# Summing eight gathered rows with two engines: halves of the group, or even and odd slots

### Which function is being tuned?

```python
u = jnp.take(u_tab, eid, axis=0)                                   # 128 rows of 1024 per token
act = jax.nn.gelu(jnp.einsum('chkd,cd->chk', u, hc)) * gate
v = jnp.take(v_tab, eid, axis=0)                                   # 128 rows of 1024 per token
return jnp.einsum('chk,chkd->cd', act, v)
```

### What does the change do?

A group's even slots (0, 2, 4, 6) are summed by VectorE and its odd slots (1, 3, 5, 7) by TensorE, where it was 0 to 3 and 4 to 7. The gathers keep their order, and each waits for the engine that now uses its slot.

```diff
+        DVE_ROWS, PE_ROWS = range(0, GRP, 2), range(1, GRP, 2)
...
-                        pe.wait_ge(vs[BYDVE + i].sem, 16 * (G + 1))
+                        pe.wait_ge(vs[PE_ROWS[i]].sem, 16 * (G + 1))
                         for b in range(2):
                             m = nc.tensor.matmul(ps[:, mixed_banks(t) + b, :], diag[:, s, i, :],
-                                                 gv[:, BYDVE + i, b * 512:(b + 1) * 512], start=first, stop=last)
+                                                 gv[:, PE_ROWS[i], b * 512:(b + 1) * 512], start=first, stop=last)
...
-                            if j < BYDVE:
-                                pool.wait_ge(summed.sem, BYDVE * (G - 1) + j + 1)
+                            if j in DVE_ROWS:
+                                pool.wait_ge(summed.sem, BYDVE * (G - 1) + j // 2 + 1)
                             else:
-                                pool.wait_ge(mixed.sem, BYPE * (G - 1) + j - BYDVE + 1)
+                                pool.wait_ge(mixed.sem, BYPE * (G - 1) + j // 2 + 1)
...
-                                             scale=wgt[:, s, BYDVE + i:BYDVE + i + 1]).then_inc(diagd.sem, 1)
+                                             scale=wgt[:, s, PE_ROWS[i]:PE_ROWS[i] + 1]).then_inc(diagd.sem, 1)
...
-                    for j in range(BYDVE):
+                    for i, j in enumerate(DVE_ROWS):
                         dve.wait_ge(vs[j].sem, 16 * (G + 1))
-                        if n == 0 and j == 0:
+                        if n == 0 and i == 0:
...
-                        dve.wait_ge(summed.sem, BYDVE * G + j + 1)
+                        dve.wait_ge(summed.sem, BYDVE * G + i + 1)
```

### What did one profiled run look like?

The page is one execution under the profiler, slowest core; times in us unless marked ns, Lnnn a source line. Parts: engine busy times, 40 slices in busy tenths (PEclk is TensorE's granted clock), DMA queues, the critical chain, the costliest instruction groups (busy, mean ns, idle before and its releaser), DMA issues. The chain is left out here.

```text
span 4999.0 us, 39872 instructions
## 1 busy us (share of the span) xinstructions
PE 3376.6 (68%) x11700; PEld 2228.4 (45%) x11700; DVE 2682.5 (54%) x5153; ACT 600.2 (12%) x1592; POOL 1813.1 (36%) x1668
## 2 busy tenths in 40 slices
PE   7768985445454554454796343553998798998798
PEld 2344433222232222222575111221886587886587
DVE  0254326888988978663555888765333401333401
ACT  0232011000000000001311000100001200101200
POOL 0052001777777777772400677775000000000000
PEclk9877997766676676766898676776998699997699
DMA  6103413999999999993072899998762142762142
GB/s 225 44 7 100 128 58 125 411 406 384 410 407 366 409 395 388 378 383 146 24 229 91 338 377 369 399 409 337 254 222 79 62 161 90 252 227 79 60 160 101
DMA packets 530476, 1185.73 MB, mean 237 GB/s; under 512 B 31956, under 2 KB 269268, under 8 KB 529526
## 3 DMA queue, kind: packets, MB, share of 16 engines
q0 software_dynamic: 221184, 805.40, 41.2%
q1 hardware_dynamic: 304984, 374.06, 21.8%
q10 hardware_dynamic: 4128, 4.19, 0.2%
HBM read 1174.10 MB, written 9.44 MB: 237 GB/s over the span
## 5 line engine op out<-in xcount | busy, mean ns | idle before, releaser
L1327 PE MATMUL ps<-gv,diag 128*128 128x512 f32 x1536 | 889.2, 744 | 1127.2 <-DMA gv<-in_v_tab,eid 734.0
L1355 POOL DMA_INDIRECT gu<-in_u_tab,eid x768 | 823.5, 1072 | 954.0 <-POOLq L131 720.5
L1449 DVE CUSTOM_DVE_ANT_0 junk<-gu,htok 128x1024 f32<-128x1024 f32 x768 | 940.9, 1225 | 358.9 <-DMA gu<-in_u_tab,eid 333.9
L1327 PEld LDWEIGHTS ps<-gv,diag 128*128 128x128 f32 x1536 | 363.7, 244 | 1638.8 <-issue 1181.4
L1364 POOL DMA_INDIRECT gv<-in_v_tab,eid x768 | 831.6, 1083 | 243.6 <-issue 220.4
L1721 PE MATMUL ps<-hT,wring 128*128 128x256 f32 x2816 | 621.6, 382 | 33.2 <-PEq L131 33.2
L1721 PEld LDWEIGHTS ps<-hT,wring 128*128 128x128 f32 x2816 | 539.8, 192 | 109.1 <-issue 34.7
L1469 DVE SCALAR_TENSOR_TENSOR acc<-gv,wgt,acc 128x1024 f32<-128x1024 f32 x378 | 485.7, 1285 | 18.4 <-DMA gv<-in_v_tab,eid 4.7
L1733 PE MATMUL ps<-hff,wring 128*128 128x256 f32 x1408 | 310.4, 379 | 0.0
L1785 DVE TENSOR_TENSOR hff<-sgf,ps 128x256 f32<-128x256 f32 x88 | 35.5, 419 | 509.1 <-ACT sgf L1759 509.1
L1733 PEld LDWEIGHTS ps<-hff,wring 128*128 128x128 f32 x1408 | 267.6, 190 | 36.3
(11 more groups left out here) (233 smaller groups left out, 3735.0 us busy)
## 6 DMA issues: line engine op xcount, KB each, us to landing
wring<-in_w_mod SPq DMA_DIRECT2D x24, 2048.0 KB, 14.4
lslot<-in_ada_w SPq DMA_DIRECT2D x32, 1536.0 KB, 10.2
wring<-in_ffn_w_gate SPq DMA_DIRECT2D x44, 1024.0 KB, 7.0
wring<-in_ffn_w_up SPq DMA_DIRECT2D x44, 1024.0 KB, 9.2
wring<-in_ffn_w_down SPq DMA_DIRECT2D x44, 1024.0 KB, 5.0
wring<-in_w_in SPq DMA_DIRECT2D x48, 512.0 KB, 5.7
kT<-in_ada_w SPq DMA_DIRECT2D x16, 768.0 KB, 4.3
ktok<-in_ada_w SPq DMA_DIRECT2D x16, 768.0 KB, 4.3
```

Source lines behind the costliest of these rows:

```text
L1327: m = nc.tensor.matmul(ps[:, mixed_banks(t) + b, :], diag[:, s, i, :], gv[:, BYDVE + i, b * 512:(b + 1) * 512], start=first, stop=last)
L1355: nc.gpsimd.indirect_dma_start(gu[:, j, :], None, ub, bass.IndirectOffsetOnAxis(ap=eid[:, t, n * GRP + j:n * GRP + j + 1], axis=0)).then_i ...
L1449: v.tensor_tensor_reduce(out=junk[:], in0=gu[:, j, :], in1=htok[:, t % 2, :], scale=1.0, scalar=0.0, op0=ALU.mult, op1=ALU.add, accum_out= ...
```

### How long did it take before?

| | before |
|---|---|
| median of 3 runs | 4996.4 us (4993.02 to 5003.34) |
| profiled execution | 5000.75 us, span of the profile 4999.0 us |
| granted TensorE clock, mean | 0.801 |
| busy: TensorE / VectorE / ScalarE / GpSimd | 68% / 54% / 12% / 36% of the span |
| u gathers (L1355), 768 | 823.5 us busy, mean 1072 ns |
| v gathers (L1364), 768 | 831.6 us busy, mean 1083 ns |
| VectorE's v sums (L1469), 378 | 485.7 us busy, mean 1285 ns |
| TensorE's v sums (L1327), 1536 | 889.2 us busy, mean 744 ns |

### What did the forecast say?

The prediction took GpSimd's one-after-another issue of row gathers as the bound. Slot waits came out even and VectorE's idle time took the stretch, leaving 2 x 2 = 4 us gained at the stage ends: 4993 us, range 4978 to 5007.

### Faster or slower?

New time over old: 1.0071, so slower.

The changed kernel takes 5038.64 us (median of 9 runs, 5021.43 to 5049.51) against 5002.24 us (10 runs, 4993.02 to 5012.44): the ratio is 1.0071, 95% interval 1.0057 to 1.0086, slower. The profiled execution took 5039.56 us, with a span of 5037.8 us.

What follows compares the result with a forecast made beforehand.

Steps and rivals of the forecast that it cites:

- GpSimd's issue stream bounds the gather stages: Where the change acts, GpSimd issues row gathers one after another; from 2000 to 2125 us this fills 124.9 of 125 us.
- So the sums count only where GpSimd waits for a slot: In the gather stages, sums affect time only through GpSimd's waits for gv slots: 10.7 us for VectorE in 1000 us.
- The sums stretch and VectorE's idle time takes it: In a group, VectorE's 5.25 us of sums stretch by 1 to 2 us, absorbed by its 3.25 us u-row wait.
- Slot 1 comes free about even: After a group where VectorE is late, TensorE frees slot 1 after 2.2 us, against 2 x 1.31 us from VectorE: even.
- strongest counter-case: TensorE, starting slowly after a late group, holds slot 1 for 1 to 3 us longer: 5010 us; slower, chance 0.14.
- The end of each stage: At the end of both gather stages, spread rows let TensorE finish some 2 us sooner: 4 us in all, 0.1%.

### Why was the prediction wrong?

**The main cause.** The forecast was 4993 us, between 4978 and 5007. The kernel became 36 us slower instead (5002.24 to 5038.64 us, ratio 1.0071, 1.0057 to 1.0086), because GpSimd, whose issue stream sets the pace, is held when the issue of a gather starts during a VectorE sum with two inputs in SBUF: the issue then ends 0.81 us after the sum. Four sums in one burst hold one issue for long and then run in step with the stream; with every second row VectorE waits between sums, above all in the last tile of each layer, and each lone sum can hold an issue for up to 1 us. Sums after a wait of their own went from 13 to 142, issues held by sums for over 0.2 us from 103 to 169, and the time in this from 52.9 to 102.3 us in the profiled executions. When every sum took its second input from PSUM, even and odd slots took 4957.05 us and halves 4955.46 us: the difference was gone, with the sums of the even slots as lone as in the changed kernel. When VectorE waited for all four rows first, so that the sums were one burst again with the slots still alternating, the kernel took 4971.44 us; the kernel before took 4995.67 us beside these runs.

**GpSimd's issue stream bounds the gather stages: right.** Before, the 1,534 intervals between issues at 0.935 + 0.30 us each, 219.1 us of longer issues and 9.5 us of waits for slots are 2123.1 us, of the 2130.2 us that the two stages last; in the other five profiled executions the same sum is short by 6 to 7 us. The gap between two issues is nearer 0.305 us than 0.30, which is 7.7 us over all of them. That GpSimd was busy all the time didn't mean, though, that its instructions were as short as they could be: 933 ns at the least, against means of 1072 and 1083 ns, is 219.1 us, nearly all of it held time, in the kernel before.

**"So the sums count only where GpSimd waits for a slot": the step that failed.** The prediction let VectorE act on the stream through slots alone, and so put the effect of spaced sums on the issues at nothing. VectorE acts on it also by running at all: the issues became 30.7 us longer, of the 40.6 us that the two gather stages grew. The trace of the kernel before had it: in a group of the last tile the first issue in a burst of sums took 1.53 us and the next ones 1.02, where undisturbed ones took 0.94. The DMA engines' busy share of 0.99, which the prediction names beside this, pointed the same wrong way: from 3200 to 3400 us it read 1.00 at 383 GB/s after and 1.02 at 406 before.

**The sums stretch and VectorE's idle time takes it: right on VectorE, and beside the point.** The forecast let VectorE's sums of a group end 1 to 2 us later and its wait for the next u row shrink. VectorE's waits for v rows rose from 5.0 to 177.0 us, and its waits for u rows before the dot products fell from 333.9 to 215.6 us. VectorE wasn't late. Breaking up the burst was the cost: 141 sums no longer ran straight behind the one before them in their group, where it had been 12.

**Slot 1 comes free about even: mostly right.** After a late group, slot 1 was to come from TensorE as early as it had from VectorE. GpSimd's waits for slots rose from 9.5 to 20.1 us, some 11 us of the 41 us in the profiled executions. Part of that is the forecast's own strongest counter-case, a slowly starting TensorE: four waits for it of 1.1 to 3.7 us after late groups, 7.5 us together, where the forecast's slower case had 4 to 10 of some 2 us. A difference in how late VectorE's routing made some groups is in it too, and wasn't separated.

**The end of each stage: right for TensorE, not shown in the time.** The forecast had TensorE finish some 2 us sooner at the end of each stage, 4 us in all. The last of its matmuls started 10.9 us after the last issue before and 7.6 after in the first stage, 10.4 and 6.8 in the second. From the second stage's last issue to the end of the program the time went only from 1531.6 to 1531.0 us; between the stages it went from 485.5 to 479.7, but the part ahead of the gathers, where nothing was changed, was itself 4.5 us longer. A gain of 4 us can't be read from this.

### What carries over to other kernels?

Where GpSimd's indirect gathers set the pace, compare the mean of an issue with its least: here the difference, 1072 and 1083 against 933 ns, was nearly all time in which VectorE held it. Let VectorE's instructions with two SBUF inputs run in bursts, with the waits for their data ahead of the burst, or take one input from PSUM; the two runs that did the latter (0.9921 and 0.9918) left the running sum out, so they show the cause and not a finished kernel. With even and odd slots, the waits for all four rows moved ahead of the sums brought 0.9945 of the time of the kernel before, although VectorE then waited longer.

### What did the runs show of the hardware?

The hold goes almost one way: with 169 issues held by sums, a sum took 1283 to 1351 ns, median 1285, while a v gather's issue took from 933 to 2959 ns. A sum that starts during an issue isn't held to that issue's end: the one at 3392.98 us of the kernel after started 0.11 us into an issue and took 1.28 us. The four longest sums, 1328 to 1351 ns, are ones in which an issue started 0.07 to 0.10 us after the sum's start and wasn't held. The held issue ends 0.81 us after VectorE's instruction, whether that is a sum, a dot product or a tensor_tensor of the routing; the longest, near 3 us, start in the routing's 2.29 us instruction.

Two inputs in SBUF aren't the whole rule. A tensor_scalar whose one full-sized input is a gv row (0.75 us) held all four issues that started during it, before and after, to the same 0.81 us. A tensor_reduce of 2.29 us with one input held none of the 7 that started during it before. What sets the tensor_scalar apart wasn't tried.

A DMA busy share of 0.99 to 1.03 stood beside anything from 378 to 410 GB/s in stretches of the gather stages. Here it says that transfers were under way, not that no more could be moved.
